# Convolution taps on ScalarE and VectorE, a transposing DMA for the second norm, and three smaller edits to a hybrid decoder block

**Profile.** One profiled execution on the slowest core, in us unless ns is written; L12 is line 12 of the kernel. 1 busy time (PEld: TensorE's weight loads), 2 busy tenths in 40 slices (PEclk: granted clock), 3 DMA queues, 4 the chain that ended last, 5 costly groups with the idle time before them and its releaser, 6 DMA issues.

```text
span 1014.9 us, 15424 instructions; the slowest of 8 cores (1009.5 to 1014.9 us)
## 1 busy us (share of the span) xinstructions
PE 974.9 (96%) x5574; PEld 526.6 (52%) x5574; DVE 435.5 (43%) x678; ACT 376.3 (37%) x668; POOL 24.6 (2%) x52
## 2 busy tenths in 40 slices
PE   0889999999999999999999999999999999999997
PEld 0435646455556554455555645555464655444455
DVE  3535467776877664566544212122221212223223
ACT  3434285948586742445534111111111111111112
POOL 2000000000000000000000000000000000000000
PEclk9999999999999999999999999999999999999999
DMA  6982405100003544334387040203003053323112
GB/s 125 237 199 46 79 1 94 33 1 2 1 1 55 113 97 112 116 119 140 124 176 150 1 84 1 43 1 64 21 5 79 2 125 125 125 106 119 63 63 59
DMA packets 18947, 78.74 MB, mean 78 GB/s; under 512 B 2224, under 2 KB 2224, under 8 KB 15792
## 3 DMA queue, kind: packets, MB, share of 16 engines
q0 software_dynamic: 6336, 33.03, 18.5%
q1 hardware_dynamic: 12393, 44.38, 13.2%
q10 hardware_dynamic: 135, 0.25, 0.1%
HBM read 93.05 MB, written 17.63 MB: 109 GB/s over the span
## 4 chain that ended last, share of the span: by engine, by line
PE 90%; DMA 4%; ACT 2%; issue 2%; DVE 1%; SPq 1%; POOL 0%; ACTq 0%; DVEq 0%; POOLq 0%
PE pf L830 60%; PE pf L1454 16%; PE pf L841 10%; DMA ring<-wall 3%; DMA ring<-xall 1%; ACT arena L806 1%; PE pf L859 1%; PE pf L1079 1%; SPq L747 0%; ACT L806 0%; PE pf L1254 0%; PE pf L1256 0%; PE pf L1215 0%; PE pf L1234 0%; PE pf L1304 0%
## 5 line engine op out<-in xcount | busy, mean ns | idle before, releaser
L830 PE MATMUL pf<-hT,ring 128*128 128x384 bf16 (+2 forms) x3200 | 607.8, 346 | 6.4 <-DMA ring<-wall 3.2
L830 PEld LDWEIGHTS pf<-hT,ring 128*128 128x128 bf16 x3200 | 311.9, 98 | 273.2 <-issue 11.3
L1454 PE MATMUL pf<-ring,arena 128*128 128x512 bf16 (+2 forms) x735 | 159.8, 373 | 0.0
L806 ACT ACTIVATE rtmp<-pf 128x512 f32<-128x512 f32 (+2 forms) x114 | 59.9, 531 | 203.2 <-PE pf L830 196.5
L1454 PEld LDWEIGHTS pf<-ring,arena 128*128 128x128 bf16 (+1 forms) x735 | 76.2, 105 | 78.1
L810 DVE TENSOR_TENSOR arena<-rtmp,pf 128x512 bf16<-128x512 f32 (+2 forms) x85 | 51.7, 609 | 143.1 <-PE pf L830 129.5
L806 ACT ACTIVATE arena<-pf 128x512 f32<-128x512 f32 (+11 forms) x145 | 77.7, 572 | 75.5 <-PE pf L830 68.8
L830 PE MATMUL pf<-arena,ring 128*128 128x512 bf16 (+2 forms) x320 | 70.8, 345 | 1.5 <-ACT arena L806 1.4
L806 ACT ACTIVATE rtmp<-hT 128x1024 bf16<-128x1024 f32 (+3 forms) x19 | 18.4, 967 | 130.7 <-DVE hT L810 130.7
L841 PE MATMUL pf<-ring,hT 128*128 128x512 bf16 (+1 forms) x272 | 62.6, 379 | 0.0
L806 ACT ACT_TABLE_LOAD x44 | 56.5, 1283 | 6.6 <-DVE sso L1262 3.7
(11 more groups left out here) (101 smaller groups left out, 572.9 us busy)
## 6 DMA issues: line engine op xcount, KB each, us to landing
ring<-wall POOLq DMA_DIRECT2D x24, 1024.0 KB, 11.4
ring<-xall SPq DMA_DIRECT2D x14, 512.0 KB, 8.7
arena<-xall SPq DMA_DIRECT2D x14, 512.0 KB, 4.4
x1spill<-arena SPq DMA_DIRECT2D x14, 512.0 KB, 3.0
hT<-x1spill SPq DMA_DIRECT2D x14, 512.0 KB, 4.4
out<-hT SPq DMA_DIRECT2D x14, 512.0 KB, 2.6
ring<-wall POOLq DMA_DIRECT2D x12, 256.0 KB, 10.6
ring<-wall POOLq DMA_DIRECT2D x6, 512.0 KB, 5.8
```

The lines of the kernel that those rows point to most:

```text
L806: P.op("act", lambda E: E.activation(out=rs(out), in_=rs(in_), func=func, **kw), reads=reads, writes=writes, dur=dur, aset=ASET[func] if f ...
L830: last = E.matmul(pb(bk)[:, 0:ncol], lhsT=sl[:, o_:o_ + 128], rhs=rhs[:, c, :], start=(c == 0), stop=(c == kc - 1))
L1454: last = E.matmul(pb(bk)[0:CH, 0:w], lhsT=act_v(c)[:, r0:r0 + CH], rhs=rl[c], start=(c == 0), stop=(c == 21))
```

**Timings so far.**

| what | value |
|---|---|
| time, median of 3 | 1013.63 us (1013.42 to 1047.32) |
| profiled execution, its time | 1016.44 us |
| its span (slowest core, core 4) | 1014.9 us |
| spans of the cores | 1009.5 to 1014.9 us |
| busy on core 4: PE, DVE, ACT | 974.9, 435.5, 376.3 us |
| chain that ended last, core 4: PE | 90% |
| chain, core 4: DMA | 4% |
| PE busy in 25:50 and 50:75 us, core 4 | 21.54 and 21.84 us |
| DMA share in those stretches, core 4 | 1.01 and 0.93 |
| DVE busy in 50:75 and 75:100 us, core 1 (odd) | 17.53 and 18.46 us |
| DVE busy in 400:500 us, core 4 | 58.10 us |
| turns of the second norm, core 4 | 414.7 to 551.0 us, 17 tiles |
| DVE SCALAR_TENSOR_TENSOR 128x512 f32, mean | 600 ns |
| DMA x1spill<-arena, 512 KB and 480 KB, issue to landing | 3.0 and 10.3 us |

**Task.**

```python
h = rmsnorm(x, norm_mix_g)
proj = h @ w_in        # q, f, i, g, c, bg, xb: 512 wide each; gate_a, gate_b: 1024 each
y_a = hgrn2_mixer(q, f, i, g, lb, hg_norm_g) @ w_branch_a   # gated linear recurrence, 4 heads of 128
u = c_gate * xb
y = causal_depthwise_conv(u, conv_w)      # 3 taps per channel
y_b = (b_gate * y) @ w_branch_b
x = x + (sigmoid(gate_a) * y_a + sigmoid(gate_b) * y_b) @ w_out
h2 = rmsnorm(x, norm_ffn_g)
x = x + (silu(h2 @ w_ffn_gate) * (h2 @ w_ffn_up)) @ w_ffn_down
return rmsnorm(x, norm_final_g)
```

**Change tried.**

1. In the middle blocks (1 to 3 of an even core, 1 and 2 of an odd one) the taps are one ScalarE multiply and two VectorE multiply-adds over `u`; the first and the last block keep the matmuls.
2. The normed tiles ahead of the FFN are turned by a transposing DMA into hT, where VectorE multiplies them by the gain in place, if the tile's width divides by 16 (the widths 120 and 102 stay on TensorE).
3. Row transfers of a width with no divisor from 12 to 16 are made as two DMAs (102 as 96 and 6).
4. The first two x tiles, the constants and two GpSimd instructions are issued ahead of the branch; the gates' constants are computed after the first norm; on even cores the late constants wait for the fourth x tile.
5. The model's choice of PSUM banks differs (on even cores, a pair of free banks is kept), odd cores merge convolution and prefix otherwise, the FFN's activations are laid out by block, and the weights lie in DRAM in each core's loading order.

```diff
+        ch_tr = bufs("dtr", 4)
+
+        def dma_transp(xs, b_xs, gcol, dst, b_dst, t, w):
+            out = dst[:, :, t * w:(t + 1) * w]
+            P.dma("sp", lambda E: E.dma_start_transpose(out=out, in_=xs), reads=[b_xs], writes=b_dst, chan=cyc("dtr", ch_tr),
+                  nbytes=524288)
+            tt(out, out, cst[:, gcol:gcol + 8].rearrange("p (c o) -> p c o", o=1).to_broadcast([128, 8, w]), ALU.mult,
+               b_dst + [b_cst], b_dst)
...
+            def taps_vec(m):
+                i = cyc("p1s", singles)
+                a_, b_a = single(i)[:, 0:T], b_T[i]
+                actf(a_, u[:, m, 0:T], AF.Copy, [b_u, b_cst], [b_a], scale=cst[:, CW + m:CW + m + 1])
+                for k in (1, 2):
+                    stt(a_, u[:, m, k:T + k], cst[:, CW + 4 * k + m:CW + 4 * k + 1 + m], a_, [b_u, b_cst, b_a], [b_a], op1=ALU.add)
                 bb = F_()
                 mm_fm(bb, sg, b_sg, m, 8, 0, hT, b_h)
+                tt(yb_[b][0][:, m, :], a_, bankT(bb, T), ALU.mult, [b_a, bb.buf], [yb_[b][1]])
...
+            vec = 1 <= b < NB - 1
+            for m in range(4):
+                (taps_vec if vec else taps_mat)(m)
+                yield (8 if vec else 11) * MMC
...
-                        transp(xs_[0:CH, :], b_xs, G2, hTs[b], [b_hT[b][tm]], tm, CH)
+                        (dma_transp if CH % 16 == 0 else transp)(xs_[0:CH, :], b_xs, G2, hTs[b], [b_hT[b][tm]], tm, CH)
...
+def row_cuts(w):
+    if max(k for k in range(1, 17) if w % k == 0) >= 12:
+        return [(0, w)]
+    m = w // 16 * 16
+    return [(0, m), (m, w)]
...
         load_more()
         P.dma("sp", lambda E: E.dma_start(out=cst[:], in_=cst_d), writes=[b_cst], chan=b_cst, nbytes=20000)
-        for _ in range(3):
-            load_more()
-
+        load_more()
...
+        P.mark()
+        for _ in range(2):
+            load_more()
...
     def run(E, e):
+        known = {}
+        odd.run(E, e, known, 0)
         pid = E.partition_id()
         with E.If(pid & 1):
-            odd.run(E, e)
+            odd.run(E, e, dict(known), 1)
         with E.Else():
-            even.run(E, e)
+            even.run(E, e, dict(known), 1)
...
-            merge((seq(halo_gen(), conv_gen(0, P1S)), 26.0), (npre(3), 2.5))
-            merge((seq(pf_gen(3), pt_gen(2), pv_gen(3)), 16.2), (norm_gen(hTs[1], mn(1)), 2.5))
-            merge((conv_gen(1, P1S), 23.4), (npre(4), 2.5))
-            merge((seq(pf_gen(4), pt_gen(3), pv_gen(4)), 16.2), (norm_gen(hTs[2], mn(2)), 2.5))
-            merge((conv_gen(2, P1S), 23.4), (norm_gen(hTs[3], mn(3)), 2.5), (pt_gen(4), 2.5))
+            merge((seq(halo_gen(), conv_gen(0, P1S)), 26.0), (seq(npre(3), norm_gen(hTs[1], mn(1))), 5.0))
+            merge((conv_gen(1, P1S), 23.4), (seq(pf_gen(3), pt_gen(2), pv_gen(3)), 12.5), (seq(npre(4), norm_gen(hTs[2], mn(2))), 5.0))
+            merge((conv_gen(2, P1S), 23.4), (seq(pf_gen(4), pt_gen(3), pv_gen(4)), 12.5), (norm_gen(hTs[3], mn(3)), 2.5))
+            drain(pt_gen(4))
...
-        P.schedule(8)
+        P.schedule(8, not odd)
```

More of the change, by code:

```diff
@@ L34 @@
 KB = 1024
-ARENA = 88 * KB + 288
+ARENA = 88 * KB
 HT_BYTES = 16 * max(TOK_EVEN, TOK_ODD)
@@ L122, in __init__ @@
         self.lead = 0
+        self.pre = []
         for e in ENGS:
@@ L137, in _add @@
         o.extra = []
+        o.nd = 1
         o.prio = o.i - self.lead
@@ L172, in op, with dma @@
         self._add(eng, fn, reads, writes, dur, aset, None, 0)
-    def dma(self, eng, fn, reads=(), writes=(), chan=None, nbytes=524288):
+    def dma(self, eng, fn, reads=(), writes=(), chan=None, nbytes=524288, nd=1):
         if chan.dsem is None:
@@ L178, in dma, with mark, schedule @@
         self._add(eng, fn, reads, writes, 0.6 if eng == "pool" else 0.1, None, chan.dsem, nbytes)
-    def schedule(self, nbanks, window=48, hold=6.0):
+        self.ops[-1].nd = nd
+    def mark(self):
+        self.pre = [o.i for o in self.ops if o.eng in ("sp", "pool")]
+        for i in self.pre:
+            self.ops[i].prio = i - 1e6
+    def schedule(self, nbanks, strict, window=48, hold=6.0):
         ops = self.ops
@@ L201, in schedule @@
         left = len(ops)
+        pre_left = {e: sum(1 for i in self.pre if ops[i].eng == e) for e in ENGS}
+        pre_set = set(self.pre)
         for o in ops:
@@ L213, in pick @@
                     continue
[L214 to L217, removed]
+                if strict and not oldest:
+                    rest = [h or k <= j < k + n for j, h in enumerate(held)]
+                    if not any(not rest[j] and not rest[j + 1] for j in range(0, nbanks, 2)):
+                        continue
+                key = (not strict and n == 1 and not held[k ^ 1] and not oldest, max(bank_free[k:k + n]))
+                if best is None or key < best[0]:
+                    best = (key, k)
+            return None if best is None else (best[0][1], best[1])
         while left:
@@ L226, in schedule @@
                 cand = sorted(avail[e], key=lambda i: ops[i].prio)[:window]
+                if e == "pe" and head_pe < len(pend_pe) and pend_pe[head_pe] in avail[e] and pend_pe[head_pe] not in cand:
+                    cand.append(pend_pe[head_pe])
+                if pre_left[e]:
+                    first = min(i for i in self.pre if ops[i].eng == e and ops[i].fin is None)
+                    cand = [i for i in cand if i == first]
                 rows = []
@@ L255, in schedule @@
             avail[e].remove(i)
+            if i in pre_set:
+                pre_left[e] -= 1
             for v in o.vbs:
@@ L307, in number, with run @@
                     self.val[i] = ("P_" + e, n)
-    def run(self, E, e):
+    def run(self, E, e, known, part):
         ops, val = self.ops, self.val
-        known = {}
         own = "P_" + e
-        for i in self.order[e]:
+        npre = sum(1 for i in self.pre if ops[i].eng == e)
+        for i in self.order[e][:npre] if part == 0 else self.order[e][npre:]:
             o = ops[i]
@@ L327, in run @@
             if o.chan is not None:
-                o.fn(E).then_inc(self.sems[o.chan], 16)
+                made = o.fn(E)
+                for z in made if o.nd > 1 else [made]:
+                    z.then_inc(self.sems[o.chan], 16)
             else:
                 o.fn(E).then_inc(self.sems[own], 1)
-        if e == "sp":
+        if e == "sp" and part == 1:
             for b in self.finals:
@@ L341, in emit_both @@
     even.number()
+    assert odd.pre == even.pre
+    for i in odd.pre:
+        assert odd.val[i] == even.val[i] and odd.ops[i].deps == even.ops[i].deps
     def run(E, e):
+        known = {}
+        odd.run(E, e, known, 0)
         pid = E.partition_id()
         with E.If(pid & 1):
-            odd.run(E, e)
+            odd.run(E, e, dict(known), 1)
         with E.Else():
-            even.run(E, e)
+            even.run(E, e, dict(known), 1)
     @block.tensor
@@ L368, in _, with rows_start @@
         run(E, "sp")
+def row_cuts(w):
[3 more added lines that the diff above has]
+    return [(0, m), (m, w)]
+def rows_start(E, out, in_):
+    made = [E.dma_start(out=out[a:z, :], in_=in_[a:z, :]) for a, z in row_cuts(out.shape[0])]
+    return made if len(made) > 1 else made[0]
 def merge(*streams):
@@ L598, in build_prog @@
             b_hpre.append(reg_group([f"hpre{i}t{t}" for t in range(4)], "arena", O_OG + i * 8192, 8192))
-        UO = O_OG + 16384 if odd else O_MG
+        UO = 16 * max(TOK_EVEN, TOK_ODD)
         u_v, b_u = area("u", UO, 4112)
@@ L663, in pair, with act_v @@
             return tokpair(i)[0][:, 0:2 * T], pair_b[i, T]
[L665 to L674, removed]
+        act_off = {}
+        at = {"arena": 0, "misc": 0}
+        for j in range(22):
+            for b in range(NB):
+                sp = "arena" if at["arena"] + 2 * TB[b] <= ARENA else "misc"
+                act_off[j, b] = (sp, at[sp])
+                at[sp] += 2 * TB[b]
+        assert at["misc"] <= 6144
+        act_b = [[reg(f"act{j}_{b}", *act_off[j, b], 2 * TB[b]) for b in range(NB)] for j in range(22)]
+        def act_v(j, b):
+            sp, o_ = act_off[j, b]
+            return (arena if sp == "arena" else misc)[:, o_ // 2:o_ // 2 + TB[b]]
         c1s = []
@@ L703, in load_next @@
             slot_of[name] = s
-            idx = names.index(name)
+            idx = nxt["i"] - 1
             parts = SLABS[name]
@@ L746, in load_more @@
                 k = n % NX
-                P.dma("sp", lambda E: E.dma_start(out=xt1[k][0:w_, :], in_=x_d[row:row + w_, :]), reads=[xgate[n]] if n in xgate else [],
+                P.dma("sp", lambda E: rows_start(E, xt1[k][0:w_, :], x_d[row:row + w_, :]), reads=[xgate[n]] if n in xgate else [], nd=len(row_cuts(w_)),
                       writes=[b_xt1[k], xm[n]], chan=b_xt1[k])
@@ L770, in build_prog, with gate_consts @@
         P.op("dve", lambda E: E.tensor_copy(out=ident[:], in_=idf), reads=[b_idf], writes=[b_ident])
[L771 to L774, removed]
```

(78 more changed lines are left out.)

14 lines of the change are left out of this document (8 added, 6 removed).

**Outcome.** New time over old: 0.9852, so faster.

The kernel after takes 998.41 us in the median (997.54 to 1043.81) against 1013.52 us before in the same session; the ratio is 0.9852, with a 95% interval of 0.983 to 0.9875.

The account below looks back on a forecast made before the run. The prediction took TensorE as the bound from about 30 us, the first loads before that. It summed 1013.6 - 15.9 (turns and taps) - 2.5 (start) + 2 (VectorE loss) to about 997 us, range 987 to 1010.

Parts of the forecast that it names:

- Taps: Convolution in middle blocks: an even core loses half of the 512-wide taps, 3.1 us, and all 384-wide ones, 5.2 us.
- Turns: Second norm ahead of the FFN: the turns of 14 tiles leave TensorE, 7.6 us on an even core, 6.5 on odd.
- The start: First loads: issuing two x tiles ahead of the branch brings the first norm some 3 us forward, counted as 2 to 3.
- The loss of 2 us to VectorE: Middle blocks and second norm: the single u buffer and waits for transposing DMAs cost VectorE time, counted as 2 us lost.
- main mechanism: From about 30 us to the end: TensorE is the bound, so matmul time that leaves it leaves the end, 15.9 us.
- come out alike: Odd cores: losing 13.0 us of turns and taps, they were to end like even cores, about 997 us.
- The rival that did not come: Second norm: turns taking 12 us stall VectorE and TensorE for 56 us, ending about 1050 us; chance of slower 0.08.

**Why the prediction was right, and where a term was off.**

**The main cause.** The time fell from 1013.5 to 998.4 us because matmul time left TensorE on the cores that set the end. The proof is that putting back the taps and the turns of the second norm, with all else kept, brings 1011.3 us, 12.9 of the 15.1 us; the taps alone bring 1004.8 us, the turns alone 1004.9 us (middle of 1004.02 and 1005.79), so the two add. The odd cores follow the even ones only because their 102-row transfers are split in two DMAs; with these in one DMA again the kernel takes 1005.1 us.

**Taps: 8.3 us forecast on even cores (half of 6.2 and all of 5.2 us of busy time), 6.4 measured.** With the taps back on TensorE the time and the mean span of even cores are both 6.4 us longer; in the one execution that was profiled, the slowest of four, the stretch from the first projection to the recurrence took 100.0 us instead of 92.5. The step that took busy time for worth was too large by 2 us, and the trace of the kernel before had the right price. There, on core 4, a group of three taps and what follows it read (start, duration, instruction):

```profile
79.01 0.81 PE L1079 MATMUL pf<-arena,diagw 128*128 128x512 bf16 x3
79.66 1.89 PE L830 MATMUL pf<-hT,ring 128*128 128x512 bf16 x8
...
99.82 0.65 PE L1079 MATMUL pf<-arena,diagw 128*128 128x384 bf16 x3
100.31 1.46 PE L830 MATMUL pf<-hT,ring 128*128 128x384 bf16 x8
```

Three taps of 512 columns are busy for 0.81 us, but the next matmul starts after 0.65; of 384 columns it is 0.65 and 0.49. So a group's busy time holds the end of its last matmul, which runs beside the next group. The four groups of 512 and eight of 384 columns that leave an even core come to 6.5 us from start to start.

**Turns: 7.6 us forecast on even cores, 6.1 measured.** The forecast took the rows' busy time, 7.6 us for 112 transposes, 68 ns each. With the turns put back on TensorE the stages from the first output projection to the first down projection grew by 6.1 us, 54 ns each, and the time by 6.5. Here too the trace of the kernel before had the price, on core 4:

```profile
434.55 1.06 PE L859 MATMUL pf<-ident,rtmp 128*128 128x128 bf16 x16
435.44 1.89 PE L841 MATMUL pf<-ring,arena 128*128 128x512 bf16 x8
```

Sixteen transposes, two tiles, are busy for 1.06 us and hold the next matmul back for 0.89, which is 56 ns each and 6.2 us for the 14 tiles. The Trainium skill, page "TensorE: Matmul & The Clock Gate", section "Wait — 56ns, not 53.3ns?", gives 55.6 ns from start to start for matmuls of 128 columns at the full clock; the 54 ns measured here agree with it, and the busy time does not.

**The start: 2 to 3 us forecast, 0.6 measured in the time.** Issuing the first x tiles ahead of the branch made ScalarE read the first one 7.4 us earlier on core 4 (17.39 to 9.99 us), but the steady matmuls began only 0.5 us earlier (29.88 to 29.40), and with that issue moved back behind the branch the kernel takes 999.0 us, the mean span of even cores 1.6 us more. The first projection needs four x tiles, and core 4 read the fourth at 23.69 us with the early issue and at 23.09 without. The loads that follow fill the DMA engines either way: without the early issue 19 GB/s move in the first ten us and 255 in the next ten, with it 113 and 147. The prediction saw that the loads are saturated and still counted the earlier issue nearly in full.

**The loss of 2 us to VectorE: not found.** Waits at the shared u buffer and for the transposing DMAs were charged with 2 us. The turns landed 3.2 us after issue in the median, within the 3 to 6 us that the forecast wanted, and the in-place multiply waited 0.3 us in all on core 4. The multiply-adds of the taps took 613 ns for 384 columns and 745 for 512. The forecast priced them at 600 ns, a row that the table ahead of it gives for 512 columns but that is the mean of three widths; by width, 512 columns took 685 ns there. The low price cost nothing: TensorE was busy for 24.95 of 25 us beside a VectorE at 21.67, and its only waits for VectorE in the convolution, 0.6 and 0.4 us on core 4, stand also in the run with the taps back on TensorE.

**What was not in the sum.** Even cores also won 2.3 us in the recurrence (266.1 to 263.8 us). Every run built on the kernel after kept it, with 263.8 to 264.1 us, and the kernel before with only its transfers split had 265.7. The traces show part of what went: on core 2 before, TensorE waited there for VectorE for 0.5 and 0.4 us, which it does not in the kernel after, and its granted clock fell to 0.50 in 340 to 342 us; cores 0 and 2, whose clock fell so, took 267.0 and 266.7 us, cores 4 and 6, whose clock did not, 265.3. Which part of the change did it, the order of the work or the bank choice, stays open: no experiment took these apart. In the convolution the kernel after with its taps back needs 100.0 us and the kernel before 98.2, but it also starts it 2.3 us earlier (27.2 against 29.5), so the recurrence begins nearly where it did, at 127.2 and 127.7 us: the early start is spent by then. So the forecast of 997 us came from two terms that were too large by 3 us, a start that was too large by 2, a loss of 2 that did not come, and a gain of 2 that was not counted: its main mechanism is shown, its closeness is partly luck.

**What was missed: the split transfers.** The forecast had the odd cores "come out alike" from 13.0 us of turns and taps and the same start. They fell by 17.8 us in the mean (1009.8 to 992.0), and the step that failed is that it gave the two-part transfers of 102-row tiles no term at all. Taps and turns came near their 13.0 us: with both back on TensorE odd cores take 1004.6 us, 12.6 more. But with the 102-row transfers in one DMA again, odd cores take 1001.8 us and set the end. The kernel before had the wait already: on core 3, VectorE waited 10.8 us for a 102-row x load, and TensorE 4.4 us behind it (us in all, times, longest):

```profile
DVE arena L818 <- DMA arena<-xall: 10.8, 1, 10.8
```

```profile
PE pf L859 <- DVE rtmp L814: 4.6, 2, 4.4
```

Alone on the kernel before, the split brings odd cores to 1003.1 us and the time not at all, since even cores stay at 1010.6. So a part worth nothing by itself is worth 6.7 us of the time once another part has made its partner cores faster. (On the odd cores themselves it is worth 6.7 us in the kernel before and 9.8 in the kernel after; the 3.1 us between are not explained.)

**Why such a load is slow.** On core 3 of the kernel before, the load that VectorE waited for was issued at 536.69 us, and VectorE went on at 560.35. Three weight loads were issued from 533.5 to 538.5 us, and the DMA engines' share stood at 0.79 to 1.17 until 555; so part of the time is that of sharing, and with the split VectorE still waits 5.4 to 7.2 us. But while little but such a transfer was in flight, in the run without the split and in the kernel before, the share was only 0.33 to 0.39. In the view by stretch of core 3 of the kernel before (length, busy PE, PEld, DVE, ACT, POOL, granted clock, DMA share, GB/s):

```profile
557.00:559.00 2.00, 2.00 (x11) 0.94 (x10) 0.00 (x0) 0.00 (x0) 0.00 (x0) 1.00 0.33 111
559.00:561.00 2.00, 2.00 (x11) 0.98 (x10) 0.65 (x2) 0.00 (x0) 0.00 (x0) 1.00 0.37 154
561.00:563.00 2.00, 1.53 (x8) 0.63 (x5) 1.24 (x3) 0.67 (x1) 0.00 (x0) 1.00 0.39 160
563.00:565.00 2.00, 0.00 (x0) 0.00 (x0) 0.69 (x1) 1.98 (x4) 0.00 (x0) 1.00 0.39 152
```

The share lies around 6/16 = 0.375, and in 563 to 565 us TensorE stands still. The Trainium skill, page "DMA: Bandwidth & Descriptors", section "Why a DMA increments its semaphore by 16 and not by 1", says that such a DMA runs on the largest number of engines, up to 16, that divides the slowest dimension of both its sides, here the rows: for 102 rows that gives 6, for 96 it is 16. By that rule the share is 6/16, and the trace agrees; the trace does not name the engines.

**The rival that did not come.** The forecast gave 0.08 to an end near 1050 us. Its price of 56 us for turns that land after 12 us needed landings nearly four times as late as the 3.2 us measured. One of core 4's fourteen did take 20.0 us; VectorE had other work, and the multiply waited 0.3 us in all.

**What to carry to other kernels.**

Where one engine is full, what leaves it leaves the end, but price a short group by the time from its start to the start of what follows it, which the timeline has, and not by its busy time: taps and turns showed 15.9 us busy on an even core, 12.7 from start to start, and were worth 12.9. Look at each kind of core by itself: when even and odd cores end together, a gain on one kind is worth nothing until the other has its own. And give every clause of a change a term of its own, the plain ones too: the row count of a transfer was worth as much here as either of the two algorithmic edits, and the waits that showed it stood in the trace of the kernel before.

**What the runs showed of the hardware that was not expected.**

A transfer of 102 rows kept the DMA engines' share at 0.33 to 0.39 and let VectorE wait for 10.0 to 10.8 us on the odd cores of the kernel before and 13.5 to 15.1 us on those of the kernel after without the split, where the same rows in two transfers of 96 and 6 let it wait for 5.4 to 7.2 in the kernel after. After TensorE had stood still for 6.0 us it came back at a granted clock of 0.50, and two groups of eight matmuls took 3.63 and 2.58 us instead of 1.89. Three matmuls of 512 columns that were busy for 0.81 us held the next one back for 0.65, and sixteen transposes, busy for 1.06, for 0.89. A transposing DMA of a 128x1024 bf16 tile within SBUF landed after 3.2 us in the median on core 4, 3.0 at best and 20.0 at worst, and held SP for 1.26 us to issue; on each odd core one held it for 8.0 to 9.0 us; VectorE's multiply of such a tile in SBUF, 1217 ns, took as long as from PSUM (1220 ns for the first norm's tiles).
